# Two halves of the input in one 512-column matmul, for the keys, the sparse queries and the first eight gates

**Profiler page.** One profiled execution on the slowest core, in us unless ns is written; L12 is line 12 of the kernel. 1 busy time (PEld: TensorE's weight loads), 2 busy tenths in 40 slices (PEclk: granted clock), 3 DMA queues, 4 the chain that ended last, 5 costly groups with the idle time before them and its releaser, 6 DMA issues.

```text
span 2446.2 us, 40758 instructions
## 1 busy us (share of the span) xinstructions
PE 2422.8 (99%) x15954; PEld 2209.5 (90%) x15954; DVE 1606.9 (66%) x2446; ACT 1167.2 (48%) x1655; POOL 84.0 (3%) x115
## 2 busy tenths in 40 slices
PE   9999999999999999999999999999999989999998
PEld 8888999999998888888888888999999979999987
DVE  7777867756666676566655676555565467866755
ACT  6555554534445444334443445554554345555543
POOL 0000000000001000000000001000000100000000
PEclk9999999999999999999999999999999999999999
DMA  6546784466666667666666657645555645555553
GB/s 252 168 159 168 231 222 107 128 168 185 186 188 179 193 186 198 189 181 189 189 191 187 190 163 207 175 138 161 146 142 137 167 114 156 157 137 151 160 155 104
DMA packets 750335, 416.11 MB, mean 170 GB/s; under 512 B 44368, under 2 KB 738640, under 8 KB 750160
## 3 DMA queue, kind: packets, MB, share of 16 engines
q1 hardware_dynamic: 749328, 411.29, 59.9%
q10 hardware_dynamic: 832, 2.36, 0.3%
HBM read 408.35 MB, written 2.10 MB: 168 GB/s over the span
## 4 chain that ended last, share of the span: by engine, by line
PE 95%; DVE 2%; ACT 1%; issue 1%; DMA 0%; SPq 0%; DVEq 0%; ACTq 0%
PE ps_unit L253 34%; PE ps_unit L255 17%; PE ps_unit L258 11%; PE ps_unit L260 11%; PE ps_unit L259 11%; DVE w_lo L238 1%; PE ps_score L1040 1%; PE ps_norm L883 0%; PE ps_out L883 0%; PE ps_score L655 0%; ACT w_hi L231 0%; PE ps_score L600 0%; DMA raw<-in_w_fox 0%; PE ps_score L656 0%; PE ps_score L601 0%
## 5 line engine op out<-in xcount | busy, mean ns | idle before, releaser
L238 DVE TENSOR_TENSOR w_lo<-raw,w_hi 128x1024 fp32r<-128x1024 f32 (+1 forms) x748 | 876.1, 1212 | 225.4 <-ACT w_hi L231 225.4
L231 ACT ACTIVATE w_hi<-raw 128x1024 fp32r<-128x1024 f32 (+1 forms) x768 | 777.1, 1042 | 432.0 <-PE ps_unit L260 221.5
L253 PE MATMUL ps_unit<-a_hl,w_hi 128*128 128x512 f32 x1840 | 651.4, 396 | 0.7 <-DVE g_buf L1290 0.7
L253 PE MATMUL ps_unit<-b_hl,w_hi 128*128 128x512 f32 x1792 | 629.4, 394 | 0.6 <-DVE w_lo L238 0.6
L255 PE MATMUL ps_unit<-a_hl,w_lo 128*128 128x256 f32 x1840 | 516.1, 280 | 0.0
L255 PE MATMUL ps_unit<-b_hl,w_lo 128*128 128x256 f32 x1792 | 502.6, 280 | 0.0
L253 PEld LDWEIGHTS ps_unit<-a_hl,w_hi 128*128 128x128 f32 x1840 | 345.5, 188 | 82.3 <-DVE w_lo L238 3.6
L253 PEld LDWEIGHTS ps_unit<-b_hl,w_hi 128*128 128x128 f32 x1792 | 336.4, 188 | 77.1 <-DVE w_lo L238 0.9
L258 PE MATMUL ps_unit<-b_hl,w_hi 128*128 128x272 f32 (+1 forms) x1376 | 401.0, 291 | 1.1 <-DVE w_lo L238 0.7
L260 PE MATMUL ps_unit<-b_hl,w_lo 128*128 128x272 f32 (+1 forms) x1376 | 396.3, 288 | 0.0
L259 PE MATMUL ps_unit<-b_hl,w_hi 128*128 128x272 f32 (+1 forms) x1376 | 394.3, 287 | 0.0
(11 more groups left out here) (405 smaller groups left out, 2098.1 us busy)
## 6 DMA issues: line engine op xcount, KB each, us to landing
raw<-in_attn_w_in SPq DMA_DIRECT2D x96, 512.0 KB, 4.9
raw<-in_gla_w_in SPq DMA_DIRECT2D x96, 512.0 KB, 4.6
raw<-in_w_in SPq DMA_DIRECT2D x88, 512.0 KB, 4.9
raw<-in_w_ffn_gate SPq DMA_DIRECT2D x88, 512.0 KB, 4.7
raw<-in_w_ffn_up SPq DMA_DIRECT2D x88, 512.0 KB, 4.8
raw<-in_w_fox SPq DMA_DIRECT2D x64, 512.0 KB, 4.0
raw<-in_w_ffn_down SPq DMA_DIRECT2D x64, 512.0 KB, 4.6
raw<-in_w_out SPq DMA_DIRECT2D x32, 512.0 KB, 4.7
```

Source lines behind the costliest of these rows:

```text
L231: act.activation(hi[:, b % 4, 0:size], raw[:, b % 8, 0:size], ACT.Copy)\
L238: dve.tensor_tensor(lo[:, b % 4, 0:size], raw[:, b % 8, 0:size], hi[:, b % 4, 0:size], ALU.subtract).then_inc(lo_ready, 1)
L253: pe.matmul(dst.rearrange("p (a n) -> p a n", a=2), wh, x2[:, :, k0 + k, 0:T], start=start and k == 0, stop=False)
```

**Starting point.**

- median of 3 runs: 2447.77 us (2447.55 to 2448.21)
- the profiled execution: 2447.99 us
- its span, first to last instruction: 2446.2 us
- PE busy: 2422.8 us, 99%
- PE's weight loads busy: 2209.5 us, 90%
- DVE busy: 1606.9 us, 66%
- ACT busy: 1167.2 us, 48%
- POOL busy: 84.0 us, 3%
- mean granted clock of PE: 0.997

**Reference program.**

```python
xn = _rms(x, norm_attn[l])
(fq, fk, fv, f_logit, nq, kc, vc, ksl, vsl, kw, vw,
 nsa_gate, gate_a, gate_b) = jnp.split(xn @ w_in[l], points, axis=-1)
...
o_b = _nsa_attention(nq, kc, vc, ksl, vsl, kw, vw, nsa_gate, ...)
merged = (jax.nn.sigmoid(gate_a) * (o_a @ w_up_fox[l])
          + jax.nn.sigmoid(gate_b) * (o_b @ w_up_nsa[l]))
```

**Change tried.**

`mm_unit` gets `2 * T` for all units of the three stages but the tails (12 key and value units, 12 units of the pairs, 8 gates), and DVE reads them with `evac_both` in place of `evac`. `evac_both` learns to raise `evacuated` by more than one, and the counts of `halves` are renumbered, since 32 reductions join it.

```diff
-        def evac_both(dve, U, n, i, dst, added, count, ps=None):
+        def evac_both(dve, U, n, i, dst, added, count, ps=None, last=1):
...
-            dve.tensor_tensor(dst, dst, RS[:, 0:T], ALU.mult).then_inc(evacuated, 1)
+            dve.tensor_tensor(dst, dst, RS[:, 0:T], ALU.mult).then_inc(evacuated, last)
...
-        H_FOX, H_GATE, H_OUT, H_FF, H_GL = -1, 23, 43, 59, 195
+        H_FOX, H_NKV, H_NQ, H_GATE, H_OUT, H_FF, H_GL = -1, 31, 43, 55, 75, 91, 227
...
-                    mm_unit(pe, U, 0, 0, A2)
+                    mm_unit(pe, U, 0, 0, A2, T if s == 2 else 2 * T)
...
-                mm_unit(pe, U_NQ, 4, i, A2)
+                mm_unit(pe, U_NQ, 4, i, A2, 2 * T)
...
-                mm_unit(pe, U_NQ + 1, 4, i, A2)
+                mm_unit(pe, U_NQ + 1, 4, i, A2, 2 * T)
...
-                mm_unit(pe, U_NQ + 3, 4, i, A2)
+                mm_unit(pe, U_NQ + 3, 4, i, A2, 2 * T)
...
-                mm_unit(pe, U_GATE + m, 0, 0, A2)
+                mm_unit(pe, U_GATE + m, 0, 0, A2, 2 * T)
...
-                    evac(dve, U, 0, 0, kraw[:, g], last=more)
+                    evac_both(dve, U, 0, 0, kraw[:, g], halves, H_NKV + 4 * k + g + 1, last=more)
...
-                    evac(dve, U, 0, 0, vraw[:, g - 3], last=more)
+                    evac_both(dve, U, 0, 0, vraw[:, g - 3], halves, H_NKV + 4 * k + g, last=more)
...
-                evac(dve, u[0], 4, i, qmr[:, 0])
+                evac_both(dve, u[0], 4, i, qmr[:, 0], halves, H_NQ + 3 * i + 1)
...
-                evac(dve, u[1], 4, i, qmr[:, 1])
+                evac_both(dve, u[1], 4, i, qmr[:, 1], halves, H_NQ + 3 * i + 2)
...
-                evac(dve, u[3], 4, i, G[:, bass.ds(8 * T + T * i, T)])
+                evac_both(dve, u[3], 4, i, G[:, bass.ds(8 * T + T * i, T)], halves, H_NQ + 3 * i + 3)
...
-                evac(dve, U_GATE + m, 0, 0, G[:, (12 + m) * T:(13 + m) * T])
+                evac_both(dve, U_GATE + m, 0, 0, G[:, (12 + m) * T:(13 + m) * T], halves, H_GATE + m + 1)
```

**Effect.** About level: a run takes 0.32% more time than it did.

The changed kernel takes **2455.91 us**, the median of 7 runs (2455.75 to 2456.22), against 2448.13 us of the kernel before in the runs beside it (7 runs, 2447.55 to 2448.58): a ratio of 1.0032, 95% interval 1.0022 to 1.0041. It is slower by 7.8 us, more than the 4.9 us that this kernel's measurement can tell. The profiled execution took 2455.78 us, 7.79 more than that of before.

A forecast was written before the change was run, and what follows sets the result against it. PE's instruction stream, with the places where it waits, was taken to bound the kernel. Waits of +7.9 us less 1.5 us of gains gave net +6.4 us, 2447.77 + 6.4 = 2454.2 us; range 2450.0 to 2457.5.

The forecast's parts named there:

- drops of PE's clock: Rival: PE's clock drops after one or two of the longer new waits, giving 2456 to 2457.5 us; chance 0.10.
- (a): Key slot 0: the idle behind its evacuation covers nothing, so the longer evacuation delays PE's next transposes by +0.71 us.
- (b): Slots 3 to 6: three longer evacuations on DVE's path to slot 6, less 0.57 us of slack: +1.56 us.
- (c): Slots 9 to 10: PE's slot 10 follows slot 9's evacuation with no slack counted: +0.71 us.
- (d): Slot 14 to the first query unit: one longer evacuation, less 0.38 us of slack: +0.33 us.
- (e): Query pairs 1 to 3, at PE's fourth unit: two evacuations on the path in each, less some idle; together +3.29 us.
- (f): Gates 0 to 2: the evacuations of gates 0 and 1 delay work PE waits for: +1.28 us.
- sixteen gains: Sixteen of the 32 changed PE units keep their 0.093 us each, not running into a wait: -1.5 us.
- the +0.71 per evacuation: DVE's added time at each changed evacuation: 1.04 us for reduction, wait and multiply against 0.33 us for the plain multiply.
- the hidden evacuations: Rival: DVE's idle hides the longer evacuations, the whole 3.0 us gain arrives, 2444.8 us, no change; chance 0.10.
- the half-hidden: Rival: waits in the key stage hidden, those of pairs and gates paid: +2.5 us, 2450.3 us; chance 0.10.
- The cheap long matmul: Rival: a 512-column matmul takes the 0.118 us of a 256-column one, giving near 2390 us; chance 0.02.

**Why the prediction was right.**

2455.9 us lies in the range of 2450.0 to 2457.5 and on the forecast side, 1.7 above the forecast. Of that, 1.1 us are the terms (net 7.50 for 6.4), and 0.34 is start-up in the profiled execution; that the kernel before took 2448.13 us in these runs, not 2447.77, is as much. The bounds of the terms, 2452.5 to 2455, were too narrow: their upper end stands for a net 7.1, and 7.50 was measured. That the time lies in the range all the same is luck, since the range above 2455 was there for drops of PE's clock, and none came. What was right is the mechanism, the places and the sign.

The terms by their net delays (how much more PE's shift grows from the first unit of the stretch to the place that waits; the gains are what the shift loses over the sixteen units):

| term | predicted, us | measured, us |
|---|---|---|
| (a) slot 0 | 0.71 | 0.71 |
| (b) slots 3 to 6 | 1.56 | 1.76 |
| (c) slots 9 to 10 | 0.71 | 0.79 |
| (d) slot 14 to the query unit | 0.33 | 0.51 |
| (e) pairs 1, 2, 3 | 0.77, 1.26, 1.26 | 0.96, 1.36, 1.36 |
| (f) gates 0 to 2 | 1.28 | 1.37 |
| sum of the waits | 7.9 | 8.8 |
| sixteen gains | -1.5 | -1.34 |

Every place that was named pays, and no other: the eleven waits above lie in (a) to (f), but for the last 0.40 us, at the transposes of head 7, where 0.31 us of wait were before and gate 4's gain went as foretold. In the pairs I had followed DVE to the `w_lo` of the fourth unit; PE's rows of idle stand a little earlier, at the second head's transposes (0.55, 0.95 and 0.94 us at 393.79, 430.40 and 467.02), whose weights DVE writes ahead of that `w_lo`. The gain per unit held where PE does not come out of a wait: gates 6 to 19 take 525.13 to 603.41, 78.28 us for 14 units, 5.591 each, with 5.586 read before. Straight behind a new wait a unit kept 0.03 to 0.09 us, least in slot 6 and in pair 0's first; that is what the sixteen gains lack, and why it is so was not tried.

The size that was off is **the +0.71 per evacuation**. It came from one pair of rows, of the shortest kind: the trace of before has others that hold DVE 1.06 to 1.07 us. In slots 0, 3 and 4 the pair occupies DVE 1.06 to 1.07 us, +0.73. In slots 5, 9 and 14 it is 1.12, +0.79, above the upper bound of 0.75: the multiply begins 0.78 us after the reduction (264.07, 264.85), not 0.72 (257.42, 258.14). That is the whole excess of (c).

In (b) and (d) a second number failed, **the 0.05 for the release** of the bank. I read it at transposes that waited for DVE; a unit needs 0.15: the multiply of slot 5 ends at 264.85 + 0.42 = 265.27, and slot 6 starts at 265.42; 339.12 + 0.43 and 339.70 say the same. The earlier trace rows had it already, 295.41 to 295.55. So the slack was 0.10 smaller in both.

In (e) and (f) **the idle that I took for cover** was no cover. Of 0.17 before the softmax I let 0.14 be used up; after the change the same 0.17 stands there, for its releaser is DVE itself, the slope table of L684, which stands behind the evacuation. In pair 1 the 0.30 shrank only to that 0.17, so it covered 0.13 and not 0.27. In pairs 2, 3 and gate 0 the sum came out nearly right by luck, for another reason, which the bounds had named: beside GpSimd's copies (410.41 to 413.27 in pair 2) the multiply now takes 0.48 us and the slope behind them 0.34, where before the slope took 0.48; +0.64 in place of +0.71 - 0.14. The softmax of pair 1 after the change, and the slope of pair 2 before it:

```profile
377.38 0.42 DVE L694 CUSTOM_DVE_ANT_0 g_buf<-ps_score,g_buf 128x256 f32<-128x256 f32 x1 [0.17 <-DVE g_buf L684]
...
408.39 0.48 DVE L684 TENSOR_SCALAR g_buf<-con 128x256 f32<-128x256 f32 x1
```

The rivals: the hidden evacuations fall with the run that pays for fourteen of them, the half-hidden with (a) to (d). The clock did not drop: behind each of the new waits, up to 1.63 us long, the stretch of 5 us ran at full granted clock (1.00, the level of 2.4 GHz). Two of the stretches (columns as in the earlier trace rows, the clock third from the end):

```profile
265.40:270.40 5.00, 4.98 (x29) 4.41 (x30) 4.03 (x4) 1.06 (x1) 0.00 (x0) 1.00 0.98 284
...
493.30:498.30 5.00, 5.00 (x29) 4.40 (x30) 4.86 (x9) 1.53 (x2) 0.00 (x0) 1.00 0.76 202
```

The fall to 0.54 near the start had another such wait shortly before it, 1.82 us at 8.05. That is one way in which it differs from these; whether it is the one that counts no run here shows, since none tried two in a row. The cheap long matmul falls with the 5.591 us a unit.

**What to carry to other kernels.**

Price an edit that loads a second engine by what stands behind it in that engine's queue, not by its busy share: eighteen longer evacuations of 32 were free and fourteen cost all, at 66% load. Before idle time is counted as cover, ask what ended it: idle that waits, over another engine, for the very instruction that grows, or for the engine's own result, moves with it. And a form that pays in one place (0.09 us a unit in a stream that never waits) is worth applying unit by unit, where the other engine has room.

**What was not expected of the hardware.**

The longer distance from reduction to multiply has a row. DVE's wait for the reduction is an instruction of its own in eight places (its line in the trace; columns: engine, operation, count, duration in ns least/median/greatest, first and last start):

```profile
L305 DVEq EVENT_SEMAPHORE  x8: 21/21/21, 264.8 to 339.1; - x8
```

These are the eight changed units of slots 5 to 14, whose multiply raises `evacuated` by two; there the multiply starts 0.78 to 0.80 us after the reduction's start. Everywhere else, where it raises it by one, no such row exists and the distance is 0.71 to 0.73. The runs that change a part of these slots have the row for just that part: three of them where slots 5, 9 and 14 change, five where 6, 8, 10, 11 and 13 do. So a step of two instead of one seems to cost some 0.07 us at each place; but all places with a step of two lie in slots 5 to 14, and a kernel with steps of one there was not tried.
